# Two transformer blocks on one core: turned queries and keys in banks of their own, and a weight piece rounded ahead of the squares

## The chip, the cores and the metric

The kernel runs on one core of a Trainium2 chip. The metric is the device time of one execution in microseconds (us). Engines are named as in the profile: PE (TensorE, matrix products and transposes), DVE (VectorE), ACT (ScalarE), POOL (GpSimd), SP (the engine that issues the DMAs).

## The reference

A sequence of 256 tokens of width 1024 goes through two models of two layers each. What matters here are the two layers of the first model. Cut to that:

```
for i in range(2):
    proj = rms_norm(h, attn_norm[i]) @ w_in[i]        # split into c_q, c_kv, k_rope, dq, dk, dv, iq, ik, iw, sq, sk, sv
    q  = rms_norm(c_q) @ mla_w_uq[i]                  # 6 heads of 64 + 32, rotary on the last 32
    kv = rms_norm(c_kv) @ mla_w_ukv[i]                # 6 heads: 64 of key, 64 of value
    mla_k = concat(kv[..., :64], rope(k_rope))
    mix = concat(softmax heads (6, of 96), top-64 selected heads (5), stick-breaking heads (5))
    h = h + mix @ w_o[i]
    h = h + (silu(hf @ w_gate[i]) * (hf @ w_up[i])) @ w_down[i]
    h = h + sigmoid(rms_norm(h) @ w_ple_gate[i]) * (p[i] @ w_ple_proj[i])
```

All is float32.

## The kernel before

The program is written out by hand, engine by engine; each engine has its queue in order, and semaphores tie the queues together. Nothing is reordered by a scheduler: the order of the calls below is the order of work.

**Weights.** All weights come in pieces of up to 2048 columns (1 MB) through a ring of three buffers `raw`. For each piece ACT writes a rounded copy `w_hi` (L802, in `split_upto`), DVE writes the rest `w_lo = raw - w_hi` (L1419), and PE multiplies three times (L2358 to L2360, L2366 to L2368, L2645 to L2647). `w_hi` and `w_lo` are rings of three too, so a piece can be rounded once the piece three before it is used up (`piece_used`), and SP can load the next piece into a `raw` buffer once its `w_lo` is written (`lo_ready`). `used(stage)` rounds the piece that is three behind the first one of that stage.

**From `mixing` to `heads`.** Queries and keys of the six heads of 96 are made by tokens, in `qcat` and `kcat`. To be multiplied they must be turned: `cat(l, c)` for c = 0 to 5 turns a pair of heads, the first three of the queries and the last three of the keys. PE turns a pair with four transposes into a PSUM bank (L2709), and an engine copies it from there to `qT` or `kT`: ACT for the queries (L866, bank 7), DVE for the keys (L1683, bank 5). Three pairs share one bank, so PE turns a pair only when the copy of the pair before it is done. Between them stand on PE: the values of the stick-breaking heads (L2699 to L2701), half of the product `dq` (`row_block`, L2645 to L2647, bank 6), and `turned_pair(6)` (L2863, bank 1), which turns two blocks of finished outputs; ACT rounds these (L974) and DVE writes their rest (`rest_pair`, L1838). DVE also scales `dq` out of bank 6 (`two_along`, L1628, semaphore `rt_d`). Then the loop of `heads` begins: the scores of head 0 (L2879, bank 0), the first of the `out_rows` (products with `w_o` into banks 4 to 7, L2366 to L2368), which need all turned pairs copied and `rest_pair` done, then the scores of head 1, and so on; DVE adds the bias and finds the maximum (`logits`, L1819), ACT takes the exponential (`exps`, L966).

**From one layer to the next.** At the end of the first layer ACT rounds the eight blocks of the new `h` (L1014), squares them (`squared`, L1019) and then rounds the weight piece `sq` of the second layer. POOL adds the squares up: three additions of 128x512 (L672) and one of 128x256 (L673), then `acc_done`. PE meanwhile multiplies the pieces `tok` (L2358 to L2360), then `sq` in two `row_block`s of 24 products each, with `stats` (L2395: the sums over partitions, which wait for `acc_done`) between the two. From `stats` follow the mean on DVE (L1484), the power on POOL (L678) and the factor with which ACT and DVE scale the tokens (L875, L1694).

Of the kernel before, what the change touches and what calls it, by code (L numbers as in the profile page):

```python
# [13 lines left out]
P = 128  # L14
D = 1024
S = 256
# [8 lines left out]
QK = NOPE + ROPE  # L25
# [25 lines left out]
RH = 3  # L51
# [204 lines left out]
def bass_two_blocks(nc, weights, x_in, p_in, cols_in, consts_in, onehot_in, tables_in, final_in, mem_in,  # L256
                    w2_in, out):
    ctx = ExitStack()
    with ctx:
# [35 lines left out]
        PS = [ctx.enter_context(nc.psum_tensor(f"ps{i}", [P, 512], F32)) for i in range(8)]  # L295
# [3 lines left out]
        ident = cst[:, C_ID:C_ID + P]  # L299
# [140 lines left out]
        E = {n: sem(n) for n in names}  # L440
# [87 lines left out]
        B_IQ, B_IK, B_DK, B_SQ, B_SK, B_S4, B_K4, B_DQ = 0, 4, 5, 6, 8, 10, 11, 12  # L528

        CATS = [(src, dst, a) for src, dst in ((qcat, qT), (kcat, kT)) for a in range(0, MLA_H, 2)]  # L530
        NJ = MLA_H + DSA_H

        HALVES_2 = {9: ((1, 0),), 10: ((1, 1),), 12: ((2, 0),), 13: ((2, 1),), 20: ((3, 0),), 21: ((3, 1),)}
# [253 lines left out]
        def _(act):  # L787
# [39 lines left out]
            def used(stage, i=0):  # L827

                split_upto(FIRST[stage] + i + 1 + RH)
# [39 lines left out]
            def mixing(l):  # L869
                m = NORM["attn", l] % 2  # L870
                first, behind = FIRST["tok", l], FIRST["sq", l]
                for p in range(first, behind):
                    split_upto(p + 1 + RH)
                act.wait_ge(E["rstd_ready"], NORM["attn", l] + 1)
                nc.scalar.activation(tok[:, 0, :], PS[6][:, 0:TOK], ACT.Copy, scale=nrs[:, m, 0:1]).then_inc(E["tok_a"], 1)  # L875
                if l == 0:
                    tables_out()
                used(("sq", l))
                spread_out(("attn", l), ACT.Copy)
                mask, ident_r = mask_at(l)  # L880
                act.wait_ge(E["cst_in"], 16)
                nc.scalar.activation(mask, smask[:, 0:P], ACT.Copy)
                nc.scalar.activation(ident_r, ident, ACT.Copy).then_inc(E["mk_ready"], 1)
                used(("sk", l))
                used(("s4", l))

                def index_queries(i):
                    nc.scalar.activation(allT[:, B_IQ + 2 * i:B_IQ + 2 * i + 2, :],
                                         PS[6 + i][:, :].rearrange("p (b s) -> p b s", b=2), ACT.Copy).then_inc(E["iq_a"], 1)

                stick_abs(0)
                stick_abs(1)
                used(("iq", l), 0)
                index_queries(0)
                stick_abs(2)
                stick_abs(3)
                used(("iq", l), 1)
                index_queries(1)
                stick_abs(4)
                stick_logs()  # L900
                ahead(ACT.Exp)
                g = gains(("mla_q_norm", l), 3) + gains(("mla_kv_norm", l), 2)
                act.wait_ge(E["dk_t"], l + 1)
                nc.scalar.activation(allT[:, B_DK, :], PS[2][:, 0:S], ACT.Copy).then_inc(E["dk_a"], 1)
                used(("ikdk", l))
                low_rank(l, 4, (0,), g[0:1])
                index_score()
                index_score()
                used(("cq", l))
                low_rank(l, 5, (1, 2), g[1:3])  # L910
                index_score()
                index_score()
                index_score()
                index_score()
                stick_weights(0)
                used(("ckv", l))
                low_rank(l, 2, (3, 4), g[3:5])
                index_score()
                index_score()
                stick_weights(1)  # L920
                act.wait_ge(E["q_half"], l + 1)
                act.wait_ge(E["lrs_ready"], l + 1)
                for half in range(2):
                    if half:
                        stick_weights(2)
                        act.wait_ge(E["piece_used"], FIRST["uq", l] + 1)
                    nc.scalar.activation(qcat[:, 0, 3 * half:3 * half + 3, :],
                                         PS[4 - 2 * half][:, 0:3 * QK].rearrange("p (a b) -> p a b", a=3), ACT.Copy,
                                         scale=rstd[:, 0:1]).then_inc(E["uq_a"], 1)
                used(("uq", l))  # L930
                stick_weights(3)
                for half in range(2):
                    if half == 0:
                        act.wait_ge(E["kv_half"], l + 1)
                    else:
                        act.wait_ge(E["piece_used"], FIRST["ukv", l] + 1)
                    heads_ = PS[4 - 2 * half][:, 0:384].rearrange("p (a b) -> p a b", a=3)
                    nc.scalar.activation(kcat[:, 0, 3 * half:3 * half + 3, 0:NOPE], heads_[:, :, 0:NOPE], ACT.Copy,
                                         scale=rstd[:, NT:NT + 1])
                    nc.scalar.activation(vmla[:, 0, 3 * half:3 * half + 3, :], heads_[:, :, NOPE:NOPE + VDIM], ACT.Copy,  # L940
                                         scale=rstd[:, NT:NT + 1]).then_inc(E["ukv_a"], 1)
                    if half == 0:
                        stick_weights(4)
                        cat(l, 0)
                cat(l, 1)
                cat(l, 2)
                used(("ukv", l))
                n["B"] += SB_H
                n["G"] += 2
                n["O"] += SB_H  # L950

            def heads(l):
# [17 lines left out]
                def rounded_pair(k0):  # L970
                    n["tr"] += 1
                    act.wait_ge(E["tr_done"], n["tr"])
                    for k in range(2):
                        nc.scalar.activation(xT[:, 0, place(("o", l), k0 + k), :], PS[1][:, S * k:S * k + S], ACT.Copy  # L974
                                             ).then_inc(E["xhi"], 1)

                rounded_pair(6)
                exps(0)
                exps(1)
                act.wait_ge(E["p_in_s"], 16 * (l + 1))  # L980
# [159 lines left out]
            for l in range(DEPTH):  # L1140
# [10 lines left out]
                p = FIRST[("w_o", l)]  # L1151
# [10 lines left out]
                p = FIRST[("ple_gate", l)]  # L1162
# [18 lines left out]
                def finished(q):  # L1181
                    for d in (2 * q, 2 * q + 1):
                        act.wait_ge(E["h_v"], KD * NORM[after] + d + 1)
                        if l == 0:
                            rounded(after, after, d)
                        else:
                            squared(after, d)

                for q in range(KD // 2):
# [3 lines left out]
                    if q:  # L1193
                        finished(q - 1)
                finished(KD // 2 - 1)
                if l == 0:
                    for d in range(KD):
                        squared(after, d)
                split_upto(p + 4 + RH)


            def turned(j):
# [172 lines left out]
            for l in range(DEPTH):  # L1375
# [12 lines left out]
                p = FIRST[("w_out", l)]  # L1388
# [14 lines left out]
        def _(dve):  # L1403
# [276 lines left out]
            def cat(l, c):  # L1680
                dve.wait_ge(E["cat_t"], len(CATS) * l + c + 1)
                _, dst, a = CATS[c]
                nc.vector.tensor_copy(dst[0:QK, a:a + 2, :], PS[5][0:QK, :].rearrange("p (b s) -> p b s", b=2)  # L1683
                                      ).then_inc(E["cat_d"], 1)

            def mixing(l):
# [113 lines left out]
            def heads(l):  # L1800
# [41 lines left out]
                dve.wait_ge(E["piece_used"], FIRST["dq", l] + 1)  # L1842
                two_along(allT[:, B_DQ:B_DQ + 2, :], 6)
                cat(l, 3)
                rest_pair(6)
                cat(l, 4)
                cat(l, 5)
                logits(0)
                logits(1)
                select(1)  # L1850
# [481 lines left out]
        def _(pe):  # L2332
# [369 lines left out]

            def cat(l, c):
                src, dst, a = CATS[c]
                if c % 3:
                    pe.wait_ge(E["cat_a" if c < 3 else "cat_d"], len(CATS) // 2 * l + c % 3)
                for j in range(2):
                    for t in range(NT):
                        i = nc.tensor.transpose(PS[7 if c < 3 else 5][0:QK, j * S + t * P:j * S + t * P + P], src[:, t, a + j, :], ident)  # L2709
                i.then_inc(E["cat_t"], 1)  # L2710

            def mixing(l):
# [19 lines left out]
                p = at("sq")  # L2732
                pe.wait_ge(E["lo_ready"], p + 1)
                row_block(p, x, PS[4], 0, 0)
                stats(("attn", l))
                row_block(p, x, PS[4], 1, P).then_inc(E["piece_used"], 1)
                p = at("sk")
                pe.wait_ge(E["lo_ready"], p + 1)
                row_block(p, x, PS[5], 0, 0)
# [111 lines left out]
                pe.wait_ge(E["ukv_a"], 2 * l + 2)  # L2851
                pe.wait_ge(E["ukv_d"], 2 * l + 2)
                cat(l, 3)
                pe.wait_ge(E["o_evac"], n["G"])
                turned_pair(6)
                cat(l, 4)
                cat(l, 5)

            def turned_pair(k0):
# [7 lines left out]
            def heads(l):  # L2867
# [45 lines left out]
                    if u1 == 2 * KD:  # L2913
                        m.then_inc(E["piece_used"], 1)

                pe.wait_ge(E["cat_a"], len(CATS) // 2 * (l + 1))
                pe.wait_ge(E["cat_d"], len(CATS) // 2 * (l + 1))
                scores(0)
                pe.wait_ge(E["rt_d"], 6 * l + 6)
                for i in range(NJ):  # L2920
                    if i == 6:
                        pe.wait_ge(E["o_evac"], G0 + 1)
# [368 lines left out]
```

## Time and profile before

| | |
|---|---|
| median of 3 runs | 1505.63 us (1504.1 to 1509.23) |
| the profiled execution | 1505.66 us, of which the span in the trace is 1503.9 us |
| PE busy with matmuls | 1419.8 us, 94% of the span |
| DVE, ACT, POOL busy | 882.5 us (59%), 683.3 us (45%), 180.9 us (12%) |
| mean granted clock of PE | 0.972 of full speed |

How to read it: PE is busy for nearly the whole span, so what counts is where PE stands still and where its clock is granted at half. A wait of another engine costs nothing as long as PE does not wait for that engine in turn. In a row of the timeline the numbers are the start, the duration and, in brackets, how long the engine stood idle before it and who ended that.

### The profile page before, as it was taken

What the parts mean: (1) busy time and instruction counts of PE and PEld (TensorE: products, weight loads), DVE (VectorE), ACT (ScalarE), POOL (GpSimd) and SP (SyncE); (2) the same over time, 40 slices, a digit from 0 to 9 for tenths busy, and PEclk for the clock granted to TensorE, in tenths of its full rate; (3) what the DMA queues carried; (4) which work ended last, traced back from release to release, by engine and by line L of the source; (5) the groups of instructions that cost most, each with busy time, mean ns of one, the idle gap of its engine ahead of it and who ended that gap; (6) DMA issues with size and microseconds to landing.
All of it is one profiled execution on the core that took longest, in us unless ns stands there. A gap on an engine that the chain in (4) does not pass through costs nothing.

```text
span 1503.9 us, 24454 instructions
## 1 busy us (share of the span) xinstructions
PE 1419.8 (94%) x10298; PEld 1336.3 (89%) x10298; DVE 882.5 (59%) x1192; ACT 683.3 (45%) x987; POOL 180.9 (12%) x174
## 2 busy tenths in 40 slices
PE   7998999999889999999999885989999999999998
PEld 6997999999889889999997674989999888899997
DVE  5476655555655676555566755545546776665554
ACT  5533544334447245444345542334445565454442
POOL 2001210000110022100021200111111311020000
PEclk9999999999999899999999995999999999999999
DMA  7722255565363124775544360244554441155562
GB/s 218 207 87 83 85 197 189 176 192 180 111 182 108 57 85 141 251 228 175 194 140 164 98 214 28 90 163 169 177 199 158 156 160 57 47 190 184 170 196 83
DMA packets 159657, 225.10 MB, mean 150 GB/s; under 512 B 19081, under 2 KB 127625, under 8 KB 159548
## 3 DMA queue, kind: packets, MB, share of 16 engines
q1 hardware_dynamic: 159548, 223.55, 45.9%
q8 instruction: 81, 1.33, 0.4%
q14 instruction: 28, 0.23, 0.0%
HBM read 222.44 MB, written 1.09 MB: 149 GB/s over the span
## 4 chain that ended last, share of the span: by engine, by line
PE 82%; DVE 10%; issue 4%; ACT 3%; POOL 1%; DMA 0%; DVEq 0%; ACTq 0%; SPq 0%; POOLq 0%
PE ps L2366 17%; PE ps L2367 16%; PE ps L2368 16%; PE ps L2358 4%; PE ps L2359 4%; PE ps L2360 4%; PE ps L2645 2%; PE ps L2646 2%; PE ps L2647 2%; DVE xT L1456 2%; DVE w_lo L1419 2%; ACT w_hi L802 1%; PE ps L2997 1%; DVE h L1471 1%; PE ps L2879 1%
## 5 line engine op out<-in xcount | busy, mean ns | idle before, releaser
L1419 DVE TENSOR_TENSOR w_lo<-raw,w_hi 128x2048 fp32r<-128x2048 f32 (+4 forms) x206 | 472.2, 2298 | 277.4 <-ACT w_hi L802 275.1
L2366 PE MATMUL ps<-xT,w_hi 128*128 128x256 f32 x1600 | 463.1, 289 | 8.0 <-DVE w_lo L1419 6.9
L802 ACT ACTIVATE w_hi<-raw 128x2048 fp32r<-128x2048 f32 (+4 forms) x206 | 386.5, 1879 | 162.6 <-PE ps L2368 80.1
L2367 PE MATMUL ps<-xT,w_hi 128*128 128x256 f32 x1600 | 456.1, 285 | 0.0
L2368 PE MATMUL ps<-xT,w_lo 128*128 128x256 f32 x1600 | 455.8, 285 | 0.0
L2366 PEld LDWEIGHTS ps<-xT,w_hi 128*128 128x128 f32 x1600 | 310.5, 194 | 12.6 <-DVE w_lo L1419 7.5
L2367 PEld LDWEIGHTS ps<-xT,w_hi 128*128 128x128 f32 x1600 | 310.5, 194 | 0.6
L2368 PEld LDWEIGHTS ps<-xT,w_lo 128*128 128x128 f32 x1600 | 310.3, 194 | 0.0
L2366 PE MATMUL ps<-hT,w_hi 128*128 128x256 f32 x640 | 182.7, 285 | 5.4 <-DVE hT L1919 4.6
L2367 PE MATMUL ps<-hT,w_hi 128*128 128x256 f32 x640 | 182.1, 284 | 0.0
L2368 PE MATMUL ps<-hT,w_lo 128*128 128x256 f32 x640 | 182.0, 284 | 0.0
L2366 PEld LDWEIGHTS ps<-hT,w_hi 128*128 128x128 f32 x640 | 123.9, 194 | 6.3 <-issue 4.9
L2367 PEld LDWEIGHTS ps<-hT,w_hi 128*128 128x128 f32 x640 | 123.9, 194 | 0.0
L2368 PEld LDWEIGHTS ps<-hT,w_lo 128*128 128x128 f32 x640 | 123.8, 193 | 0.0
L738 POOL TENSOR_TENSOR work<-work,PTb 128x512 f32<-128x512 f32 x38 | 50.8, 1338 | 460.5 <-ACT work L1118 310.2
L2358 PE MATMUL ps<-w_hi,xT 128*128 128x512 f32 (+3 forms) x224 | 87.8, 392 | 15.0 <-DVE w_lo L1419 7.8
L1916 DVE TENSOR_TENSOR work<-work,ps 128x512 f32<-128x512 f32 x54 | 37.1, 687 | 94.5 <-POOL work L738 58.2
L2645 PE MATMUL ps<-xT,w_hi 128*128 128x256 f32 (+1 forms) x288 | 86.4, 300 | 4.4 <-DVE w_lo L1419 4.4
L1128 ACT ACTIVATE hT<-work 128x512 fp32r<-128x512 f32 x54 | 34.1, 632 | 123.5 <-DVE work L1916 123.5
L2360 PE MATMUL ps<-w_hi,xT 128*128 128x512 f32 (+3 forms) x224 | 84.4, 377 | 0.0
L2359 PE MATMUL ps<-w_lo,xT 128*128 128x512 f32 (+3 forms) x224 | 84.3, 376 | 0.0
L2646 PE MATMUL ps<-xT,w_hi 128*128 128x256 f32 (+1 forms) x288 | 83.5, 290 | 0.0
(332 smaller groups left out, 2041.7 us busy)
## 6 DMA issues: line engine op xcount, KB each, us to landing
raw<-in_w_up_dram SPq DMA_DIRECT2D x54, 1024.0 KB, 5.4
raw<-in_w_down_dram SPq DMA_DIRECT2D x54, 1024.0 KB, 5.1
raw<-in_w_gate_dram SPq DMA_DIRECT2D x22, 1024.0 KB, 5.3
raw<-in_w_in_dram SPq DMA_DIRECT2D x14, 1024.0 KB, 5.3
raw<-in_a_w_in_dram SPq DMA_DIRECT2D x10, 1024.0 KB, 5.4
raw<-in_w_o_dram SPq DMA_DIRECT2D x8, 1024.0 KB, 4.9
raw<-in_w_ple_gate_dram SPq DMA_DIRECT2D x8, 1024.0 KB, 5.0
raw<-in_w_out_dram SPq DMA_DIRECT2D x8, 1024.0 KB, 4.8
```

The lines of the kernel that those rows point to most:

```text
L738: nc.gpsimd.tensor_tensor(g, g, spread.unsqueeze(1).broadcast_to([P, 2, S]), ALU.mult).then_inc(E["ff_r"], 1)
L802: nc.scalar.activation(w_hi[:, p % RH, 0:piece_width(p)], raw[:, p % RR, 0:piece_width(p)], ACT.Copy).then_inc(E["hi_ready"], 1)
L1419: nc.vector.tensor_tensor(w_lo[:, p % RH, 0:w], raw[:, p % RR, 0:w], w_hi[:, p % RH, 0:w].bitcast(F32), ALU.subtract).then_inc(E["lo_ready ...
L1916: nc.vector.tensor_tensor(hid[:, b, :], gact[:, b, :], PS[2 * b + per_up - 1][:, :], ALU.mult).then_inc(E["ff_hid"], 1)
L2358: nc.tensor.matmul(out_, x(0, k)[:, tok], w[0][:, kk, c0:c1], start=start, stop=False)
L2359: nc.tensor.matmul(out_, x(0, k)[:, tok], w[1][:, kk, c0:c1], start=False, stop=False)
L2360: return nc.tensor.matmul(out_, x(1, k)[:, tok], w[0][:, kk, c0:c1], start=False, stop=stop)
L2366: nc.tensor.matmul(out_, w[0][:, kk, c], x(0, k), start=start and j == 0, stop=False, skip_group_check=True)
L2367: nc.tensor.matmul(out_, w[0][:, kk, c], x(1, k), start=False, stop=False, skip_group_check=True)
L2368: return nc.tensor.matmul(out_, w[1][:, kk, c], x(0, k), start=False, stop=stop, skip_group_check=True)
L2645: nc.tensor.matmul(out_, hi, x(0, k), start=k == 0 and j == 0, stop=False, skip_group_check=True)
L2646: nc.tensor.matmul(out_, hi, x(1, k), start=False, stop=False, skip_group_check=True)
```

## The change

Three things change in the first model; the second model is untouched.

1. The six turned pairs go to banks 7, 7, 7, 5, 7, 6. The fifth (`cat(l, 4)`) is copied by ACT now, the sixth stays with DVE. On PE the fifth comes ahead of `turned_pair(6)`; it waits for ACT's third copy, and the sixth waits for `rt_d` (bank 6 read out). The scores of head 0 wait for DVE's first copy alone; the rest is waited for behind them. On ACT the rounding of the weight piece of `used(("ukv", l))` moves behind the rounding of the pair 6.
2. At the end of the first layer ACT rounds the piece `sq` of the second layer ahead of the eight squares, not behind them.
3. In the second layer `stats` moves behind the second `row_block` of `sq`.

```diff
+        CAT_BANKS = (7, 7, 7, 5, 7, 6)
@@ ACT, mixing
                 cat(l, 1)
                 cat(l, 2)
-                used(("ukv", l))
+                cat(l, 4)
@@ ACT, heads
                 rounded_pair(6)
+                used(("ukv", l))
                 exps(0)
@@ ACT, end of a layer
                 finished(KD // 2 - 1)
+                split_upto(p + 4 + RH)
                 if l == 0:
                     for d in range(KD):
                         squared(after, d)
-                split_upto(p + 4 + RH)
@@ DVE, heads
                 cat(l, 3)
+                cat(l, 5)
                 rest_pair(6)
-                cat(l, 4)
-                cat(l, 5)
                 logits(0)
@@ PE, cat
-                if c % 3:
-                    pe.wait_ge(E["cat_a" if c < 3 else "cat_d"], len(CATS) // 2 * l + c % 3)
+                if c in (1, 2, 4):
+
+                    pe.wait_ge(E["cat_a"], 4 * l + {1: 1, 2: 2, 4: 3}[c])
@@ PE, mixing
                 row_block(p, x, PS[4], 0, 0)
-                stats(("attn", l))
+                if l == 0:
+                    stats(("attn", l))
                 row_block(p, x, PS[4], 1, P).then_inc(E["piece_used"], 1)
+                if l:
+                    stats(("attn", l))
@@
                 cat(l, 3)
+                cat(l, 4)
                 pe.wait_ge(E["o_evac"], n["G"])
                 turned_pair(6)
-                cat(l, 4)
+
+                pe.wait_ge(E["rt_d"], 6 * l + 6)
                 cat(l, 5)
@@ PE, heads
-                pe.wait_ge(E["cat_a"], len(CATS) // 2 * (l + 1))
-                pe.wait_ge(E["cat_d"], len(CATS) // 2 * (l + 1))
+
+                pe.wait_ge(E["cat_d"], 2 * l + 1)
                 scores(0)
-                pe.wait_ge(E["rt_d"], 6 * l + 6)
+                pe.wait_ge(E["cat_a"], 4 * (l + 1))
+                pe.wait_ge(E["cat_d"], 2 * (l + 1))
```

The order on PE between `mixing` and `heads`, before (`ps7` is bank 7; x4 are four transposes, one pair; `cst,work` the turned pairs, `cst,xs` the finished outputs, `ps0<-work` the scores of head 0):

```order
L2647 MATMUL ps6<-xT,w_lo 128x256
L2709 MATMUL ps7<-cst,work 96x128 x4
L2709 MATMUL ps5<-cst,work 96x128 x4
L2863 MATMUL ps1<-cst,xs 128x128 x4
L2709 MATMUL ps5<-cst,work 96x128 x8
L2879 MATMUL ps0<-work 128x256
```

The same place of the changed program:

```order
L2649 MATMUL ps6<-xT,w_lo 128x256
L2712 MATMUL ps7<-cst,work 96x128 x4
L2712 MATMUL ps5<-cst,work 96x128 x4
L2712 MATMUL ps7<-cst,work 96x128 x4
L2871 MATMUL ps1<-cst,xs 128x128 x4
L2712 MATMUL ps6<-cst,work 96x128 x4
L2887 MATMUL ps0<-work 128x256
```

Of the three pairs of keys, two followed each other through bank 5 behind the finished outputs; now one stands ahead of them in bank 7 and one behind them in bank 6.

DVE at that place, before (the copies of turned pairs are the rows `work<-ps5`, and `xT<-ps1` is `rest_pair`):

```order
L1628 TENSOR_TENSOR work<-ps6,PTb 128x512
L1683 COPY work<-ps5 96x512
L1838 TENSOR_TENSOR xT<-ps1,xT 128x256 x2
L1683 COPY work<-ps5 96x512 x2
L1819 ISA Lb,nmax<-ps0,Tdsa 128x256
```

And changed:

```order
L1631 TENSOR_TENSOR work<-ps6,PTb 128x512
L1686 COPY work<-ps5 96x512
L1686 COPY work<-ps6 96x512
L1841 TENSOR_TENSOR xT<-ps1,xT 128x256 x2
L1822 ISA Lb,nmax<-ps0,Tdsa 128x256
```

Two copies instead of three stand there, and no copy stands behind `rest_pair` any more.

ACT at the end of the first layer, before (`xT<-h` rounds blocks of h, `xs<-h` squares them, `w_hi<-raw` rounds pieces of weights):

```order
L1014 ACTIVATE xT<-h,col 128x256 x4
L1019 ACTIVATE xs<-h 128x256 x8
L802 ACTIVATE w_hi<-raw 128x2048 x2
L802 ACTIVATE w_hi<-raw 128x1536
L875 ACTIVATE work<-ps6,nrs 128x488
```

And changed:

```order
L1017 ACTIVATE xT<-h,col 128x256 x4
L804 ACTIVATE w_hi<-raw 128x2048
L1022 ACTIVATE xs<-h 128x256 x8
L804 ACTIVATE w_hi<-raw 128x2048
L804 ACTIVATE w_hi<-raw 128x1536
L877 ACTIVATE work<-ps6,nrs 128x488
```

One of the three roundings passes the eight squares.

## Rows read from the trace of the kernel before

**Rows 1.** The page, part 4: the chain that ended last, by engine.

```profile
PE 82%; DVE 10%; issue 4%; ACT 3%; POOL 1%; DMA 0%; DVEq 0%; ACTq 0%; SPq 0%; POOLq 0%
```

**Rows 2.** Timeline, first layer, turned pairs: start, us, engine, line, operation, count, idle before.

```profile
120.65 1.03 PE L2709 MATMUL ps<-cst,work 128*96 128x128 f32 x8
...
121.28 0.60 ACT L866 ACTIVATE work<-ps 96x512 f32<-96x512 f32 x1 [2.72 <-PE ps L2709]
...
121.72 0.69 DVE L1683 COPY work<-ps 96x512 f32<-96x512 f32 x1
121.77 1.90 ACT L802 ACTIVATE w_hi<-raw 128x2048 fp32r<-128x2048 f32 x1
...
122.46 0.64 PE L2709 MATMUL ps<-cst,work 128*96 128x128 f32 x4 [0.34 <-DVE work L1683]
123.58 0.64 ACT L974 ACTIVATE xT<-ps 128x256 fp32r<-128x256 f32 x2
124.24 0.76 DVE L1838 TENSOR_TENSOR xT<-ps,xT 128x256 fp32r<-128x256 f32 x2 [1.84 <-ACT xT L974]
...
125.65 0.64 PE L2709 MATMUL ps<-cst,work 128*96 128x128 f32 x4 [2.54 <-DVE work L1683]
...
127.16 1.62 PE L2879 MATMUL ps<-work 96*128 96x256 f32 x4 [0.87 <-DVE work L1683]
...
130.78 0.82 PE L2879 MATMUL ps<-work 96*128 96x256 f32 x4
```

**Rows 3.** Timeline of PE, second layer: third and fourth pair, scores of head 1.

```profile
515.40 1.03 PE L2709 MATMUL ps<-cst,work 128*96 128x128 f32 x8
...
526.29 0.82 PE L2879 MATMUL ps<-work 96*128 96x256 f32 x4
```

**Rows 4.** Timeline, from the first layer to the second, several engines.

```profile
415.16 2.55 ACT L1019 ACTIVATE xs<-h 128x256 f32<-128x256 f32 x8
416.56 1.29 POOL L672 TENSOR_TENSOR Pb<-xs 128x512 f32<-128x512 f32 x1 [22.73 <-ACT xs L1019]
417.62 5.07 ACT L802 ACTIVATE w_hi<-raw 128x2048 fp32r<-128x2048 f32 x3
...
420.62 2.66 POOL L673 TENSOR_TENSOR Pb<-Pb 128x256 f32<-128x256 f32 x1
422.75 0.58 PE L2645 MATMUL ps<-xT,w_hi 128*128 128x256 f32 x1 [4.41 <-DVE w_lo L1419]
...
431.02 0.28 PE L2645 MATMUL ps<-xT,w_hi 128*128 128x256 f32 x1
```

**Rows 5.** The chain in order of time, same place: start, us, what.

```profile
419.55 3.16 DVE w_lo L1419
```

**Rows 6.** Timelines of DVE and POOL at the start, the first layer's additions.

```profile
16.45 2.19 DVE L1419 TENSOR_TENSOR w_lo<-raw,w_hi 128x1952 fp32r<-128x1952 f32 x1 [0.35 <-ACT w_hi L802]
17.80 2.00 POOL L672 TENSOR_TENSOR Pb<-xs 128x512 f32<-128x512 f32 x1 [16.94 <-ACT xs L1019]
21.44 5.99 DVE L1419 TENSOR_TENSOR w_lo<-raw,w_hi 128x2048 fp32r<-128x2048 f32 x2 [2.79 <-ACT w_hi L802]
22.61 2.67 POOL L673 TENSOR_TENSOR Pb<-Pb 128x256 f32<-128x256 f32 x1
```

**Rows 7.** Stretches of PE: length, busy (count), granted clock, DMA share, GB/s.

```profile
127.00:130.30 3.30, 3.14 (x13) 0.50 0.00 0
...
383.00:386.00 3.00, 2.91 (x13) 0.50 0.50 93
...
820.00:823.00 3.00, 3.00 (x16) 1.00 1.05 399
...
428.30:430.90 2.60, 2.60 (x23) 1.00 1.15 329
```

**Rows 8.** Timeline of PE: two other stands, ahead of the second and third of those stretches.

```profile
383.09 0.58 PE L2366 MATMUL ps<-xT,w_hi 128*128 128x256 f32 x1 [2.55 <-DVE w_lo L1419]
...
817.61 0.50 PE L2358 MATMUL ps<-w_hi,xT 128*128 128x512 f32 x1 [2.76 <-DVE w_lo L1419]
```

More of the change, by code:

```diff
@@ L1682, in cat @@
                 _, dst, a = CATS[c]
-                nc.vector.tensor_copy(dst[0:QK, a:a + 2, :], PS[5][0:QK, :].rearrange("p (b s) -> p b s", b=2)
+                nc.vector.tensor_copy(dst[0:QK, a:a + 2, :], PS[CAT_BANKS[c]][0:QK, :].rearrange("p (b s) -> p b s", b=2)
                                       ).then_inc(E["cat_d"], 1)
@@ L2704, in cat @@
                 src, dst, a = CATS[c]
-                if c % 3:
-                    pe.wait_ge(E["cat_a" if c < 3 else "cat_d"], len(CATS) // 2 * l + c % 3)
+                if c in (1, 2, 4):
+                    pe.wait_ge(E["cat_a"], 4 * l + {1: 1, 2: 2, 4: 3}[c])
                 for j in range(2):
                     for t in range(NT):
-                        i = nc.tensor.transpose(PS[7 if c < 3 else 5][0:QK, j * S + t * P:j * S + t * P + P], src[:, t, a + j, :], ident)
+                        i = nc.tensor.transpose(PS[CAT_BANKS[c]][0:QK, j * S + t * P:j * S + t * P + P], src[:, t, a + j, :], ident)
                 i.then_inc(E["cat_t"], 1)
```

## The prediction, made before the changed kernel ran

> **What bounds the kernel now.** I read the page first: PE is 82% of the chain that ended last and DVE 10% [rows 1], so a change pays only where PE stands still or runs at half clock. Then the timelines at the three places that the diff touches, each with the stretch's granted clock.
>
> In the first layer PE ends the third and fourth turned pair quickly (eight transposes in 0.87 us, 120.65 to 121.52) and then stands three times: 0.34 us for DVE's copy of the fourth pair, 2.54 us for the copy of the fifth, 0.87 us for the copy of the sixth [rows 2]. The middle one is not the copy itself. DVE's copy of the fifth pair stands in its queue behind the rest of pair 6, that waits 1.84 us for ACT's rounding of pair 6, and that stands behind a 1.90 us rounding of a weight piece [rows 2]. After these stands PE ran 127.0 to 130.3 at a granted clock of 0.50, 1.2 GHz [rows 7]: the scores of head 0 took 1.62 us, those of head 1 at full clock 0.82 [rows 2]. From the third pair to the scores of head 1 pass 10.13 us in the first layer (130.78 less 120.65) and 10.89 us in the second (526.29 less 515.40) [rows 2, 3].
>
> Between the layers PE stands 4.41 us, until 422.75, for the low part of piece `sq` [rows 4]. ACT spends 2.55 us on squares before it rounds that piece at 417.62, and DVE's subtraction then takes 3.16 us [rows 4, 5].
>
> **Turned pairs, step by step.** Times are those of the first layer's trace. ACT's copy of the third pair ends at 121.28 + 0.60 = 121.88; PE starts the fifth pair 0.05 us later (as it does at 122.46 behind a copy that ended at 122.41 [rows 2]), so at 121.93. Four transposes are issued in 0.44 us and their result is there after 0.64. Fifth pair 121.93 to 122.37, result 122.57; `turned_pair(6)` to 122.8; sixth pair to 123.25, result 123.45. The new wait for `rt_d` costs nothing: DVE's reading of bank 6 stands ahead of its 121.72 copy [rows 2]; without that cover the sixth pair and the scores would queue behind it.
>
> ACT: copy of the fifth pair 122.6 to 123.2, pair 6 (0.64 us) to 123.85. DVE: copy of the sixth (0.69) 123.5 to 124.2, the rest of pair 6 (0.76) to 124.9. The weight rounding now follows, 123.85 to 125.75, with the exponentials of head 0 behind it. These could start at about 125.4 and so lose some 0.3 us; PE asks for them only after the scores of head 1, so that is hidden. Without that cover PE would wait up to the 1.90 us.
>
> PE: scores of head 0 from 123.3, issued by 124.0; the first `out_rows` need the rest of pair 6, 124.95. At full clock they and what follows up to the scores of head 1 take 1.4 us (before: 127.16 to 130.78 is 3.62 us, of which 3.14 at half clock, so 2.05 at full clock, 1.57 less, less 0.63 for the scores). So the scores of head 1 stand at 126.4 and not at 130.78: **4.4 us**. In the second layer the same 5.75 us replace 10.89: **5.1 us**. What remains of standing is 0.4 and 0.9 us. Shorter stands leave the clock alone more often than long ones: after 2.55 us it was at 0.50, after 2.76 us at 1.00 [rows 7, 8]; so I take full clock. The bound below is half clock for one such stretch in each layer, about 1.5 us each.
>
> **The piece ahead of the squares.** ACT rounds `sq` from 415.16 to 417.05 (1.9 us as in [rows 2]); squares follow to 419.5. DVE's subtraction starts at 417.1. Its length depends on POOL. [Rows 6] show the two engines taking turns: a subtraction of 2.19 us ran from 16.45 to 18.64, and the addition asked for at 17.80 took 2.00 us, ending 1.16 us after it. The next two subtractions took 5.99 us together and the addition L673 asked for at 22.61 took 2.67. In the place of the change the subtraction of 3.16 us began on a running addition, and L673 ended at 423.28, 0.57 us after it [rows 4, 5]. So each holds the other until it is done, and where one of DVE's ends with an addition waiting, POOL goes first. Now the subtraction comes before the first addition (POOL's first started 1.40 us after the squares did [rows 4], now 418.45): 2.3 us, done at 419.4. PE, which ended its `tok` products at 422.75 - 4.41 = 418.34, stands 1.1 us and not 4.4, and starts `sq` at 419.45. Its 48 products at 0.12 us each (22 to 23 in 2.60 us [rows 7]) end at 425.2.
>
> The price is at POOL. First addition 419.4 to 420.55; second (1.3 us) to 421.9; the subtraction of the next piece, asked for at 421.4, takes 421.9 to 424.05 and holds the third addition until then, which ends at 425.2; the subtraction of the third piece (1536 wide, 1.6 us) takes 425.2 to 426.8; L673 ends at 427.4. `acc_done` was at 423.28 [rows 4], ahead of PE; now it comes 2.2 us after the end of `sq`, though `stats` was moved 2.9 us back. PE stands there 2.2 us, `stats` takes 0.36, and the next piece starts at 427.8, where it started at 431.02 [rows 4]: 3.2 us. Behind the waiting `stats` stand `sk` and all that follows. DVE's mean, POOL's power and the token factors move with it; ACT rounds the first piece of `iq` behind the factor, ready by about 434, and PE needs it after two more pieces, near 439: hidden. Piece `sq`'s buffer is freed 3.3 us earlier, so SP issues its next load earlier, which nothing here waits for.
>
> The trace fixes no answer on the clock after a stand of 2.2 us. Of the stands of 2.55 and 2.76 us one was followed by half clock and one not [rows 7, 8]; before the change this place ran at half clock after the 4.41 us, which is in its 8.27 us. I take half clock for one stretch, 1.5 us, since this stand comes soon after the 1.1 us one: **1.7 us** remain. From both sides: 5.4 us if POOL is never held up, nothing if the stand is 2 us longer and the clock falls.
>
> The Trainium skill (SBUF — State Buffer, "Who interferes with whom") says that DVE and GpSimd share a port pair under an exclusive lock held for the whole instruction, the loser blocking fully. This case's trace agrees: L673 ended 0.57 us after the subtraction that it met. By that rule too the moved rounding makes the additions late.
>
> **Sum.** 4.4 + 5.1 + 1.7 = 11.2 us off the profiled execution's 1505.66 us, which stands at the median of the runs, 1505.63. That gives 1494.5 us.
>
> **Rivals.** *No new stand at `stats`.* If DVE and POOL do not take turns as I read it, or the additions slip in between, `sk` starts at 425.6, 5.4 us earlier instead of 1.7: 4.4 + 5.1 + 5.4 = 14.9, 1490.8 us. For it: unheld, the four additions would be done by about 423.2 (418.45 and 1.3 each for three, less for the last). Against it: [rows 6]. Halfway lies the same stand without the fall of the clock, 1493.0.
>
> *The clock stays at half in both attention starts.* The stands of 0.4 and 0.9 us may still bring it. Then 1.5 us more per layer: 11.2 - 3.0 = 8.2, 1497.5 us. For it: the stretch of 127.0 to 130.3; against it: that stood behind 3.75 us of stands.
>
> *The turned pairs gain little.* The change does not do what it says if pair 6 and not the copies holds PE: the `out_rows` need the rest of pair 6, and if ACT, with one copy more ahead of it, is as late as before, only the last copy's 0.69 + 0.87 us go in each layer: 3.1 + 1.7, about 1501 us. Against it: the 1.90 us rounding leaves ACT's way, for 0.60 us that comes in.
>
> *Slower.* The stand at `stats` grows past all gains. Each further subtraction that gets in ahead of an addition costs 2.15 us, and only when `acc_done` is more than 11.2 us later than I have it does the kernel lose: six further subtractions; eight would give 17.2 - 11.2 = 6.0 us more than before, near 1512 us. Only three pieces can be rounded before PE frees a buffer, so this needs a hold that the trace does not show.
>
> **How the numbers follow.** Forecast 0.50, no new stand or half of it 0.17, half clock in attention 0.22, little from the pairs 0.08, slower 0.03. The predicted time is that of the forecast. The range takes in the next two cases on both sides with a little for the spread of runs (1504.1 to 1509.23 before): 1490.5 to 1499.0; outside are the last two cases, 0.11, and some of the tails. A measurement of this kernel tells about 0.3%, 4.5 us, from no change: faster 0.90, same 0.07, slower 0.03.
>
> **What the profile after would show.** The fifth pair right behind ACT's third copy, no DVE copy behind `rest_pair`, about 5.8 us from third pair to the scores of head 1, and a granted clock of 1.0 there. A stand of about 1 us ahead of `sq`, its first subtraction 2.3 us long, L673 ending some 10 us after the first square began, and a stand of about 2 us at `stats`. The prediction is wrong if the out rows still wait over 2 us for pair 6, if `stats` does not wait, or if a gain is given back: then PE waits would appear in the attention loop or at `iq` where none are now.

## The result and the profile after

| | before | after |
|---|---|---|
| median of 15 runs each, same chip | 1507.82 us (1503.62 to 1510.93) | 1502.69 us (1491.32 to 1504.98) |
| ratio | | 0.9965 (0.9953 to 0.9978) |
| profiled execution, span | 1505.66, 1503.9 us | 1501.97, 1500.2 us |
| PE busy | 1419.8 us | 1421.7 us |

The change makes the kernel 0.35% faster, 5.1 us, where 11.2 us were forecast: 1502.7 us lies outside the range of 1490.5 to 1499.0. Between the two profiled executions the difference is 3.7 us.

First the places that the change touches. Timeline of the changed kernel, the turned pairs of the first layer, all engines (start, duration, engine, line, operation, idle before):

```profile
119.96 1.03 PE L2712 MATMUL ps<-cst,work 128*96 128x128 f32 x8
...
121.24 0.64 PE L2712 MATMUL ps<-cst,work 128*96 128x128 f32 x4 [0.25 <-ACT work L868]
...
121.92 0.59 ACT L868 ACTIVATE work<-ps 96x512 f32<-96x512 f32 x1 [0.73 <-PE ps L2712]
122.16 0.60 PE L2712 MATMUL ps<-cst,work 128*96 128x128 f32 x4
122.41 0.65 ACT L976 ACTIVATE xT<-ps 128x256 fp32r<-128x256 f32 x2
122.59 0.82 PE L2887 MATMUL ps<-work 96*128 96x256 f32 x4
...
122.94 1.91 ACT L804 ACTIVATE w_hi<-raw 128x2048 fp32r<-128x2048 f32 x1
123.40 0.74 DVE L1841 TENSOR_TENSOR xT<-ps,xT 128x256 fp32r<-128x256 f32 x2
124.29 0.36 PE L2368 MATMUL ps<-xT,w_hi 128*128 128x256 f32 x1 [0.88 <-DVE xT L1841]
125.79 0.82 PE L2887 MATMUL ps<-work 96*128 96x256 f32 x4
```

The weight rounding (L804) now stands behind the rounding of pair 6, the 2.54 us stand of [rows 2] is gone, and PE waits 0.25 us for ACT's third copy and 0.88 us for the rest of pair 6 (0.4 and 0.9 us in the forecast). From the third pair to the scores of head 1 pass 5.83 us (125.79 less 119.96); in [rows 2] it was 10.13. The same two rows in the second layer, where [rows 3] have 10.89 us between them:

```profile
509.00 1.03 PE L2712 MATMUL ps<-cst,work 128*96 128x128 f32 x8
...
514.83 0.82 PE L2887 MATMUL ps<-work 96*128 96x256 f32 x4
```

That is 5.83 us again. The clock, read over stretches of PE (length, busy and count, granted clock, DMA share, GB/s), is at 1.00 behind the pairs, where [rows 7] had 0.50, and near half in the stretch that begins behind the moved `stats`:

```profile
123.00:130.00 7.00, 5.09 (x36) 1.00 0.00 0
423.00:426.80 3.80, 3.80 (x21) 0.55 1.26 262
```

Between the layers, timelines of PE, DVE and POOL:

```profile
414.54 0.39 PE L2647 MATMUL ps<-xT,w_hi 128*128 128x256 f32 x1 [1.09 <-DVE w_lo L1422]
...
422.57 0.61 PE L2397 MATMUL ps<-cst,Pb 128*128 128x1 f32 x4 [2.02 <-POOL Pb L675]
423.04 0.36 PE L2647 MATMUL ps<-xT,w_hi 128*128 128x256 f32 x1
...
412.19 2.29 DVE L1422 TENSOR_TENSOR w_lo<-raw,w_hi 128x2048 fp32r<-128x2048 f32 x1 [1.32 <-ACT w_hi L804]
416.45 5.48 DVE L1422 TENSOR_TENSOR w_lo<-raw,w_hi 128x2048 fp32r<-128x2048 f32 x2 [1.96 <-ACT w_hi L804]
...
413.46 2.17 POOL L674 TENSOR_TENSOR Pb<-xs 128x512 f32<-128x512 f32 x1 [24.54 <-ACT xs L1022]
415.71 4.60 POOL L674 TENSOR_TENSOR Pb<-Pb,xs 128x512 f32<-128x512 f32 x2
420.39 2.12 POOL L675 TENSOR_TENSOR Pb<-Pb 128x256 f32<-128x256 f32 x1
```

The stand ahead of `sq` shrank from 4.41 us [rows 4] to 1.09, and a new one of 2.02 us stands at `stats` (L2397), for POOL's last addition. DVE's first subtraction (L1422) takes 2.29 us, ends at 414.48, and the addition that was asked for meanwhile ends at 415.63, 1.15 us later: the turns of [rows 6].

So all three places came out nearly as forecast, and by the end of the first model the gain was there whole. I call lead how much earlier the same product of the same piece of program starts in one trace than in that of before; leads without rows here are worked out so. PE's last stand in it, by the timeline of PE, before and after:

```profile
778.60 0.39 PE L2366 MATMUL ps<-xT,w_hi 128*128 128x256 f32 x1 [2.55 <-DVE w_lo L1419]
```

```profile
767.13 0.38 PE L2368 MATMUL ps<-xT,w_hi 128*128 128x256 f32 x1 [2.55 <-DVE w_lo L1422]
```

778.60 less 767.13 is 11.5 us. Of these 3.7 are left at the end. The rest went in the second model, whose program is unchanged. Stretches of PE from there on, before:

```profile
780.00:1000.00 220.00, 184.18 (x1025) 0.89 0.37 124
...
1240.00:1510.00 270.00, 254.28 (x1687) 0.99 0.40 129
```

and after:

```profile
780.00:1000.00 220.00, 184.21 (x1002) 0.87 0.35 118
...
1240.00:1510.00 270.00, 251.23 (x1635) 0.97 0.40 129
```

In the first of these stretches PE is as busy as before; what fell, in both, is the clock, by 0.02. There the lead goes from 11.5 to 7.8 us at three places. The first is the stand of 2.76 us of [rows 8], behind which the kernel before ran at full clock. The changed kernel has the same stand:

```profile
806.13 0.80 PE L2360 MATMUL ps<-w_hi,xT 128*128 128x512 f32 x1 [2.74 <-DVE w_lo L1422]
```

The 3 us behind it, before and after:

```profile
817.60:820.60 3.00, 2.99 (x14) 1.00 0.63 152
```

```profile
806.10:809.10 3.00, 2.96 (x7) 0.51 0.62 161
```

The lead is 10.2 us behind it. At the second place the changed kernel runs at 0.50 from 925.8 to 935.3 us and the kernel before, over the same products, at 0.82 (936.0 to 945.5); the lead falls to 8.1 us. The last 0.3 us go near 983 us, where half clock lasts longer after a stand of 4.57 us. The lower figure of the last stretch is one place in the last attention, at `turned_pair(0)`. PE's timeline there, before:

```profile
1273.53 0.65 PE L2863 MATMUL ps<-cst,xs 128*128 128x128 f32 x4 [1.56 <-DVE xs L2086]
1274.11 0.92 PE L2997 MATMUL ps<-work 64*128 64x256 f32 x4
...
1278.97 0.47 PE L2366 MATMUL ps<-xT,w_hi 128*128 128x256 f32 x1
```

and after:

```profile
1265.62 0.66 PE L2871 MATMUL ps<-cst,xs 128*128 128x128 f32 x4 [1.56 <-DVE xs L2088]
1266.20 1.49 PE L3006 MATMUL ps<-work 64*128 64x256 f32 x4
...
1274.10 0.78 PE L2368 MATMUL ps<-xT,w_hi 128*128 128x256 f32 x1
```

The stand of 1.56 us is the same in both. Before, the four products behind it took 0.92 us; now 1.49, and a row of products further on starts 4.9 us ahead of before where it was 7.9 us ahead. The 10.2 us from there by windows of PE, before and after:

```profile
1274.20:1284.40 10.20, 9.74 (x69) 1.00 0.00 0
```

```profile
1266.40:1276.60 10.20, 10.20 (x38) 0.50 0.00 0
```

1.00 is 2.4 GHz, 0.50 is 1.2 GHz. This stretch costs 4.2 us net (a lead of 7.9 us at `turned_pair(0)`, 3.7 at the end). The Trainium skill (TensorE: Matmul & The Clock Gate, "HAM oscillation — how this bites in real kernels") reckons the loss of a throttled stretch as its length times one half. By that page 10.2 us would cost 5.1 us, an estimate; the trace agrees roughly, as slower products here also closed a later wait of 0.46 us for DVE.

### The profile page after: what moved, and what is told of

Read it like the earlier page. It is cut to its first block, busy times and chain, and to the rows that moved or that the text cites. A ratio compares the mean times of both kernels' runs of the same rounds, so it can differ in the third digit from the quotient of the medians.

```text
span 1500.2 us, 24455 instructions
## 1 busy us (share of the span) xinstructions
PE 1421.7 (95%) x10298; PEld 1338.7 (89%) x10298; DVE 880.8 (59%) x1190; ACT 684.3 (46%) x989; POOL 187.4 (12%) x174
## 3 DMA queue, kind: packets, MB, share of 16 engines
HBM read 222.44 MB, written 1.09 MB: 149 GB/s over the span
## 4 chain that ended last, share of the span: by engine, by line
PE 82%; DVE 10%; issue 4%; ACT 3%; POOL 1%; DMA 0%; DVEq 0%; ACTq 0%; SPq 0%; POOLq 0%
PE ps L2368 17%; PE ps L2370 16%; PE ps L2369 16%; PE ps L2360 4%; PE ps L2362 4%; PE ps L2361 4%; DVE xT L1459 2%; PE ps L2647 2%; PE ps L2648 2%; PE ps L2649 2%; DVE w_lo L1422 2%; ACT w_hi L804 1%; PE ps L3006 1%; DVE h L1474 1%; PE ps L2887 1%
## 5 line engine op out<-in xcount | busy, mean ns | idle before, releaser
L1422 DVE TENSOR_TENSOR w_lo<-raw,w_hi 128x2048 fp32r<-128x2048 f32 (+4 forms) x206 | 471.5, 2294 | 276.4 <-ACT w_hi L804 274.0
L804 ACT ACTIVATE w_hi<-raw 128x2048 fp32r<-128x2048 f32 (+4 forms) x206 | 386.7, 1879 | 161.4 <-PE ps L2370 81.0
```

The costliest lines, as they stand in the source:

```text
L804: nc.scalar.activation(w_hi[:, p % RH, 0:piece_width(p)], raw[:, p % RR, 0:piece_width(p)], ACT.Copy).then_inc(E["hi_ready"], 1)
L1422: nc.vector.tensor_tensor(w_lo[:, p % RH, 0:w], raw[:, p % RR, 0:w], w_hi[:, p % RH, 0:w].bitcast(F32), ALU.subtract).then_inc(E["lo_ready ...
```

## The experiments

**Theory.** The three places gain nearly what was forecast. Part of that is given back in the second model by stretches at 1.2 GHz, and which of them come depends on the moment at which the program reaches sparse places there. **Rivals.** One part of the change costs time by itself (the new stand at `stats`, or an interplay between parts); or the difference is the spread of runs. All runs below have 5 rounds, of 4 to 12 executions together, with the kernel before on the same chip; its median there was 1505.65 us for the first four, 1505.6 for the next four, 1506.1 for the last four.

| run | median us | ratio (95%) |
|---|---|---|
| pairs_only | 1496.32 | 0.9936 (0.9917 to 0.9956) |
| piece_only | 1505.24 | 0.9987 (0.9973 to 1.0000) |
| before_again | 1505.37 | 0.9993 (0.9984 to 1.0002) |
| after_again | 1502.72 | 0.9971 (0.9961 to 0.9981) |
| before_pad | 1512.81 | 1.0049 (1.0037 to 1.0061) |
| after_pad_short | 1502.46 | 0.9974 (0.9964 to 0.9984) |
| after_pad_long | 1503.92 | 1.0005 (0.9984 to 1.0027) |
| stats_later | 1495.59 | 0.9933 (0.9916 to 0.9950) |
| before_pad_kept | 1504.91 | 0.9990 (0.9981 to 0.9998) |
| before_kept | 1503.75 | 0.9981 (0.9971 to 0.9990) |
| after_kept | 1496.48 | 0.9934 (0.9922 to 0.9946) |
| best | 1491.20 | 0.9898 (0.9883 to 0.9912) |

### The parts, and both kernels once more

pairs_only is the changed kernel with parts 2 and 3 of the change undone; piece_only is the kernel before with parts 2 and 3 alone. Part 2 of it:

```diff
+                split_upto(p + 4 + RH)
                 if l == 0:
                     for d in range(KD):
                         squared(after, d)
-                split_upto(p + 4 + RH)
```

before_again and after_again are the two kernels as they stand.

> The turned pairs alone are changed (banks, engines, order); the piece sq is rounded behind the squares again and its stats stand between its two row blocks. Theory 1 (the first model gains as forecast, and the second model gives some back by stretches at half clock): scores of head 1 come 4.4 us earlier in the first layer and 5.1 us earlier in the second after their third pair, about 9.5 us gained by the first model's end; the end of the span gains less or more than that by the half clock stretches of the second model, which the clock row shows, so between 1495 and 1502 us. Theory 2 (this part costs something in every run further on): the loss stands in the first model, in the attention loop.

> The rounding of sq ahead of the squares and the moved stats alone; the turned pairs as before. Theory 1: about 1.7 us gained between the layers (3.2 us with full clock there), and the median within 3 us of the kernel before, the second model's half clock deciding the sign. Theory 2 (this part is what costs): it is slower than before by 4 us or more.

> The kernel before, unchanged, for a second profile and more times. Theory 1 with a free phase (where the half clock falls is drawn anew in each execution): another set of half clock stretches in the second model than in the first profile, and times in two or more groups some 4 us apart. Theory 1 with a fixed phase (the same kernel always meets the clock in the same way): the same stretches as in the first profile, to a microsecond.

> The changed kernel, unchanged, for a second profile and more times. Free phase: the stretch of 10.2 us at half clock that began at 1266 us may be absent, and the time is then near 1498 us; over the executions some are near 1498 and some near 1502.5. Fixed phase: the same stretches again and times near 1502.5 alone.

The turned pairs alone gain 9.3 us by the medians. That this is so near to the forecast 9.5 is partly luck: in the trace of pairs_only the two places gain 4.3 and 5.05 us, PE leads by 13.0 us at the end of the first model, since two stretches at half clock of the kernel before (at 96 and 383 us, in unchanged code) are missing, and 9.9 us are left at the end. The piece alone gains 0.4 us, nothing that can be told from no change. Both together gain 2.9 us (1505.65 less 1502.72), less than the pairs alone.

The repeated kernels rule out the spread of runs as the cause: before against itself is 0.9993, after 0.9971. Their second profiles match neither of the two expectations. Over 1240 to 1300 us the granted clock is again 1.00 in before_again and again below it in after_again (0.89, in the first profile 0.91), so the fall neither went away nor stood in the same place: it began at 1251.3 us, lasted 13.7 us and cost 6.1 us. Of a lead of 10.0 us at the end of the first model after_again has 0.8 left. In one of 27 executions the changed kernel took 1491.32 us, at a mean granted clock of 0.978, where its other executions have 0.969 to 0.973.

"A part costs time by itself" does not hold either, but piece_only does not show a gain. PE leads by 2.0 us at its first product of `tok`, all of it from unchanged code ahead of that, and by 1.9 us from `sq` to the end. The stands are those of the changed kernel (1.1 and 2.0 us), but behind `stats` half clock lasts twice as long as there:

```profile
425.50:432.30 6.80, 6.80 (x31) 0.50 0.92 206
```

So what this part of the change is worth, 1.4 us or nothing, hangs on the clock behind that stand. What differs further on is when the second model is reached. In pairs_only the half clock comes too, at another place. The row of PE's timeline ahead of the fall and the windows before and behind it:

```profile
1241.89 2.87 PE L3081 MATMUL ps<-work 128*128 128x32 f32 x24
```

```profile
1241.80:1244.80 3.00, 3.00 (x28) 1.00 0.53 138
1245.30:1255.50 10.20, 10.20 (x43) 0.50 0.13 46
```

Here the clock falls behind the 24 narrow products of 32 columns (L3081, the scores on the compressed keys), with no stand ahead of it: PE was busy 3.00 of 3.00 us.

### Moving the moment alone

before_pad puts five products of 128x128 (1.1 us, into a bank that is free there) ahead of the last attention's first scores, and nothing else; the after_pad runs are the changed kernel with three (0.7 us) and eight (1.8 us):

```diff
+                for _ in range(5):
+                    nc.tensor.matmul(PS[3][:, 0:P], ident, tri, start=True, stop=True)
```

> The kernel before with five extra 128x128 products (about 1.1 us, results unused) on PE ahead of the second model's last attention, nothing else. Theory 1 (whether the clock falls in that attention hangs on when the program comes to it): it becomes slower by more than the 1.1 us of work, because the half clock stretch between 1240 and 1280 us, absent in the three profiles of this timing and present in all three with the turned pairs changed, now appears in most executions: about 1510 to 1511 us. Theory 2 (the stretch belongs to what the change did): 1.1 us slower, about 1506.8.

> The changed kernel with three such products (about 0.7 us) at the same place. Theory 1: the time moves by something else than 0.7 us; by the first profile of the changed kernel, which would come later by just what the kernel before lacks, the stretch at 1266 us goes away and the median is near 1499. Theory 2: 1503.4.

> The changed kernel with eight such products (about 1.8 us). Theory 1: by the second profile, which met the attention about 1 us earlier than the first, this one takes the stretch away where the short one does not: 1500 to 1503. Theory 2: 1504.5.

1.1 us of products cost the kernel before 7.2 us (1512.81 less 1505.6). Its windows of PE around the place:

```profile
1254.00:1260.40 6.40, 6.40 (x51) 1.00 0.28 80
1260.50:1270.70 10.20, 10.20 (x42) 0.50 0.15 51
1281.00:1287.80 6.80, 6.80 (x26) 0.50 0.00 0
```

Two stretches at 1.2 GHz, 17 us together, where the kernel before has none; the first begins behind the 24 narrow products, PE having been busy without a gap for the 6.40 us shown. In the trace PE is 0.4 us behind before ahead of the added products and 1.5 us behind them; the next wait, 0.7 us for ACT in before, takes up 0.6 us of that, so PE comes to the narrow products 0.8 us behind before, and it ends 8.0 us behind. So about 0.5 us of shift, in code that is otherwise the same, brings the stretches, as the theory says. What sets the moments at which the clock falls no run shows.

For the changed kernel my amounts were wrong. With 0.7 us the stretch stayed (1502.5 us, not 1499) and with 1.8 us the 12 runs fell into groups, five near 1501.3, two near 1503.9 and five from 1512.7 to 1514.2 us; the profiled one, of 20.5 and 10.2 us at half clock, ended 7.5 us behind before. The 0.7 us did not even move the attention: PE's next wait, 0.70 us for ACT in the changed kernel, is gone in after_pad_short, and the lead against the changed kernel is the same within 0.1 us on both sides. So after_pad_short tests nothing about the moment, and the shift that I worked out for the other was wrong.

### Filling the two sparse places

The kept kernels change two things in the last attention. The 24 narrow products are 64 columns wide but for four (each writes a part that the next overwrites, so the same values are left), and `turned_pair(0)` moves behind the `out_rows` of its step, which covers the 1.56 us:

```diff
-                            for a in range(0, NSA_H, 2):
+                            for a in (10, 8, 6, 0, 2, 4):
...
-                    if i in (6, 19, 23):
+                    if i in (6, 23):
...
+                    if i == 19:
+                        pe.wait_ge(E["o_evac"], G0 + COMP_OUT[0])
+                        turned_pair(0)
```

> The padded kernel before (1512.8 us, with 17 us at half clock after 1260) with two edits that leave the result as it is and fill PE's sparse places in the second model's last attention: the 24 products of 32 columns that precede the compressed scores are 64 columns wide in 20 cases, and the turned pair 0, for which PE stood 1.6 us, comes behind the out rows of its step. Theory 1 (the half clock in this attention is the whole of the 7.2 us): most of it goes, 1505 to 1508 us, and the clock is 1.0 from 1240 to 1300. Theory 2 (something else costs there): the edits bring the 1.6 us of the stand at most, about 1511.

> The same two edits in the kernel before, whose profiles have no half clock in that attention. Theory 1: nothing to win but the 1.6 us stand: 1504 to 1505.6. Theory 2: like the others.

> The same two edits in the changed kernel, which lost 4.2 and 6.1 us in that attention in its two profiles. Theory 1: 4 to 7 us faster than 1502.7, so 1496 to 1498.5, and set against the kernel before with the same edits the change is then worth 7 to 9 us, its first model's 11 less what the two other half clock stretches of the second model take. Theory 2: 1.6 us at most, 1501.

The wider products cost PE nothing, 2.87 us as before. Windows of PE over 1250 to 1300, first of before_pad, then of before_pad_kept:

```profile
1250.00:1275.00 25.00, 25.00 (x149) 0.80 0.14 43
1275.00:1300.00 25.00, 22.46 (x131) 0.86 0.14 43
```

```profile
1250.00:1275.00 25.00, 24.88 (x181) 1.00 0.28 85
1275.00:1300.00 25.00, 23.39 (x161) 1.00 0.00 1
```

With the same five added products the kernel is back at 1504.9 us, 7.9 us below before_pad. The changed kernel, at 0.83 and 0.97 in these two windows, now stands at full clock in both:

```profile
1250.00:1275.00 25.00, 23.31 (x135) 0.83 0.26 81
1275.00:1300.00 25.00, 23.49 (x164) 0.97 0.00 1
```

```profile
1250.00:1275.00 25.00, 24.42 (x176) 1.00 0.29 85
1275.00:1300.00 25.00, 23.03 (x169) 1.00 0.13 44
```

The edits give 6.2 us to the changed kernel (1502.72 to 1496.48, on two chips) and 2.4 us to the one before, where no stretch falls there (1506.1 to 1503.75), so about 4 of the 6.2 are the clock. Between the two kernels with them the change is worth 1503.75 less 1496.48, 7.3 us.

### `stats` one piece later

stats_later is the changed kernel with `stats` of the second layer behind the first `row_block` of `sk`:

```diff
                 if l:
-                    stats(("attn", l))
-                along(("attn", l))
+                    along(("attn", l))
...
+                if l:
+                    stats(("attn", l))
+                else:
+                    along(("attn", l))
```

(The pieces `sq` and `sk` each have two such blocks; `along`, the scaling of `sq`, follows `stats`.)

> The changed kernel with the second layer's stats behind the first row block of sk, and the spreading product (along) behind the second. The stand of 2.0 us at stats goes and with it the half clock that followed, 1.5 us: about 3.5 us gained by the first model's end. The end follows by 3.5 us if the second model meets the clock as before, and by anything from 8 less to 2 more if it does not (theory 1); theory 2 (the moved rounding costs directly, in the additions on POOL): 3.5 us, about 1499.

Waits of PE in stats_later from 402 to 432 us (line, what it waited for, us in total, times, longest):

```profile
PE ps L2360 <- DVE xT L1459: 1.5, 1, 1.5
PE ps L2647 <- DVE w_lo L1422: 1.1, 1, 1.1
```

Of the changed kernel's stands there the one for POOL, 2.02 us, is gone, and with it the stretch at 0.55: stats_later's windows have

```profile
418.00:432.00 14.00, 14.00 (x119) 1.00 0.78 196
```

At the end of the first model PE is 15.2 us ahead of before, 3.7 more than the changed kernel: 2.0 us of stand and 1.7 of clock. The median is 7.1 us lower than the changed kernel's; the 3.4 us beyond the 3.7 are not explained by this place. The profiled execution can't explain them: it is the slowest of the six (1499.84 us, the fastest 1490.34), 2.1 us below the changed kernel's, and its last attention still has a stretch of 13.7 us at half clock.

### All of it

best is stats_later with the edits of the kept kernels.

> The changed kernel with stats behind the first row block of sk, and the same two edits. Theory 1: 3.5 us for stats and 4 to 6 for the attention: 1490 to 1494 us. Theory 2: 1494 to 1495.6 (1495.6 with stats alone).

1491.2 us, 1.0% below before and 11.5 us below the changed kernel's 1502.7. Its windows of PE over both places:

```profile
405.00:432.00 27.00, 24.69 (x182) 1.00 0.71 179
1240.00:1300.00 60.00, 57.18 (x416) 1.00 0.23 72
```

Here the lead over before is 16.8 us at the end of the first model and 16.9 at the end of the program. That is a balance and not a program without loss: 1.6 us are lost behind the stand of [rows 8], as in the changed kernel, and the filled places of the last attention bring 1.7.

## Why the prediction was wrong

- **Turned pairs.** Right: 4.30 us in the first layer (4.4 forecast), 5.06 in the second (5.1). The clock was at 1.00 behind them, the choice that was open. The prediction gives for it that shorter stands leave the clock alone more often, and the two rows beside it (half clock after 2.55 us, full after 2.76) say the opposite of that; other stands of the kernel before bear it out, 0.87 us at 138.0 and 0.85 at 801.1 with full clock behind them, 4.41 and 5.80 us (at 422.7 and 902.9) with half.
- **The piece and `stats`.** Right in mechanism and nearly in size. The stand ahead of `sq` is 1.09 us (1.1), the new one at `stats` 2.02 (2.2), half clock follows it. From the first product of `tok` to the first of `sk` pass 22.4 us (400.60 to 423.04); before it was 25.5 (405.51 to 431.02). That is 3.1 us, less 1.7 at half clock: about 1.4, forecast 1.7; in piece_only the longer half clock left nothing of it. By the rule cited from the Trainium skill (SBUF — State Buffer, "Who interferes with whom") the additions had to be late; the trace agrees, with the 1.15 us by which the addition outlasts the subtraction. The rival *no new stand* is out in the changed kernel; stats_later is what it would have been: its lead grows by 5.3 us at that place (5.4 in the rival).
- **The sum.** This is the step that failed. "4.4 + 5.1 + 1.7 = 11.2 us off the profiled execution's 1505.66" takes PE's lead at the end of the first model as the lead at the end of the program. The first held: 4.3 + 5.1 + 1.4 is 10.8, and 0.7 us more were there before the first turned pair, 11.5 in all. That 11.5 is so near to 11.2 is partly luck, since those 0.7 us are in unchanged code and were 0.7 us of delay in the second profile, with 10.0 us at that point. The second did not: 3.7 us were lost between 800 and 1000 us, 4.2 in the last attention. What the second model would do to the lead was put at nothing without a reason, and measured 7.8 us (9.2 in the second profile). Shown for the last attention, by before_pad (a shift alone brings the stretches), before_pad_kept and after_kept (the filled places take them away). For the 3.7 us the traces show the same products at half clock after and at full or nearly full clock before, but no run moved that place alone, so what brings the falls there is only argued.
- **What would show it.** "A gain is given back: then PE waits would appear" named the wrong symptom. No new wait appears in the second model; the products themselves take 1.49 us for 0.92. I had read [rows 7] and [rows 8] as a fall of the clock that belongs to a stand and its length, at the places that the change moves, and used it nowhere else. [Rows 8] held one of the places that were lost: the stand of 2.76 us with full clock behind it lies in the second model, and half clock behind the same stand cost 1.3 us. The windows of before would have warned too: a granted clock of 0.89 over 780 to 1000 us says that such falls come there anyway.
- **Range and chances.** The range held three cases of the changed places and none for the unchanged 720 us behind them. In the traces the falls of the last attention cost 4 to 13 us and come in some of the kernels and not in others, so the range had to reach to about 1505. That faster was likely was right, by little.

Open: what decides where the clock falls, what puts after_pad_long into one group or the other, where the 3.4 us of stats_later beyond its first model come from, and which of the two kept edits counts more.

## What to carry to other kernels

Where one engine is busy from end to end, work out the lead at the end of the part that changes and the lead at the end of the program apart; if they differ, compare the granted clock by windows of unchanged code before looking for waits. A place of narrow products or a stand of 1 to 2 us that runs at full clock today may fall to half when the work ahead of it moves by as little as 0.5 us. Here filling such places (wider products at equal time, other work ahead of the wait) kept the clock at full there in all four kernels that had it; the other sparse places of the second model were left as they are and still cost time. Of several small changes measure each alone and all together: here 9.3 and 0.4 us made 2.9.

## What the runs showed of the hardware

- The clock fell to 1.2 GHz with PE busy 6.40 of 6.40 us, behind 24 products of 32 columns (before_pad), for 10.2 us; no idle gap was needed. With 64 columns in 20 of the 24, in the same 2.87 us, and the stand moved, it stayed at 2.4 GHz (before_pad_kept).
- The same stand of 1.56 us at `turned_pair(0)` was followed by 1.00 before and by 0.50 after, for 10.2 us: the stand alone does not decide. The stand of 2.76 us was followed by 1.00 before and by 0.51 after.
- 1.1 us of added products cost 7.2 us, and a kernel with one fixed program (after_pad_long) ran in groups up to 12 us apart.
- POOL's addition of 128x512 took 1.29 us with no subtraction of DVE beside it [rows 4] and 2.17 us when it was asked for during one of 2.29 us, ending 1.15 us behind it.
